# Head 0 of a retention layer with value and gate pieces in turns, and the loads of x's second quarter and second half issued later

## The chip, the cores and the metric

One NeuronCore of a Trainium2 chip runs the whole kernel. The metric is the device time of one execution in microseconds (us); every time in this text is such a time. The engines are TensorE (PE, with its weight loads PEld), VectorE (DVE), ScalarE (ACT), GpSimd (POOL) and SyncE (SP). SP, ScalarE and GpSimd each have a queue of their own for the loads that they issue (ACTq is ScalarE's, q10 in the lists of DMA queues; SP's is q1); the transfers share 16 DMA engines.

## What is computed

A trunk of two layers over 256 tokens of width 1024. Layer 0 is multi-scale retention with 4 heads, layer 1 is sliding-window attention; each is followed by a mixture of experts. The change touches only the first projections of layer 0:

```python
proj = x @ w_in                      # x: 256 x 1024, w_in: 1024 x 6144
q, k, v, g = jnp.split(proj, [RET_QK_WIDTH, 2 * RET_QK_WIDTH, 2 * RET_QK_WIDTH + RET_V_WIDTH], axis=-1)
q = rope(q.reshape(B, S, RET_HEADS, RET_DK), positions)
k = rope(k.reshape(B, S, RET_HEADS, RET_DK), positions) * (RET_DK ** -0.5)
...                                  # decayed scores times v, plus a state carried over chunks, normalised: o
return (jax.nn.silu(g) * o.astype(x.dtype)) @ w_out
```

Each head has 256 query and key columns and 512 value and 512 gate columns.

## The kernel before

**Split products.** Inputs are float32. Nearly every product is made of three in a faster format: ScalarE copies an operand rounded (its high part, `split_high`, `split_x_high`), VectorE subtracts to get the low part (`split_low`, `split_x_low`), and TensorE adds high times high, high times low and low times high. So each weight goes from HBM to a ring of 2048-column slots (`ring_low`), over ScalarE and VectorE into one of three buffers (`w_parts`), and then to TensorE.

**Pieces.** The weights of layer 0's retention come in pieces of 128 x 1024 values (512 KB), two to a slot. A head has 12 pieces (`HEAD_PIECES`): four for values, four for gates, four for queries and keys. For head 0 the order is value, gate, query and key (`HEAD_0`). A value or gate piece holds two of the eight 128-row blocks of the contraction, with all 512 columns; piece i of its kind needs exactly quarter i of x (`X_QUARTERS`, two blocks, 256 KB). It is 12 products of 128 x 512: 2 blocks, 2 halves of the tokens, 3 split products. Each kind has two accumulation banks, one for each half of the tokens.

**The start.** TensorE first does 20 products of no use (`KEEP_BUSY`, line 1065). Then `project_first_v` does the four value pieces: piece 0 from the raw float32 data (line 563) without any split, pieces 1 to 3 from split data (line 568); piece 1 and 2 are split in halves of 512 columns (`split_first_high`, `split_first_low`). It is quarter 0 that piece 0 uses, quarter 1 that piece 1 uses, and so on; the split of quarter 0 is made last. `project_vg(0, 2)` does the four gate pieces (line 594), `project_qk(0)` the four query and key pieces (line 536).

**What sets the order.** Each engine runs its own list, written out by hand, with semaphore waits. SP issues the weight loads in the order of the pieces, the first ones as 256 KB and 512 KB loads, then 1 MB ones; three small loads of positions and constants stand behind the third MB. ScalarE issues x in three loads (`X_LOADS`: quarter 0, quarter 1, then quarters 2 and 3 as one) before its first split. A split of piece p waits for its load, and from p = 3 on for the end of piece p - 3 (`w_used`). ScalarE copies finished value rows out of their banks (`copy_out`), signalled by `vg_done`; the query products reuse one bank of the values and one of the gates and wait for that. GpSimd issues its own loads (the decay, norm parameters, x's rows) once the last low part of x is made (`x_split_low` at 4), since the decay overwrites where x was staged.

Of the kernel before, what the change touches and what calls it, by code (L numbers as in the profile page):

```python
# [98 lines left out]
HEAD_0 = (1, 2, 0)  # L99
# [20 lines left out]
def build(nc, d, out):  # L120
    with ExitStack() as ctx:
# [151 lines left out]
        first_piece_in = [sem(f"first_piece_in{i}") for i in range(4)]  # L273
# [122 lines left out]
        def _(sp):  # L396
# [47 lines left out]

            first = d["w_ret_in"][HEAD_0[0]]
            for i in range(3):
                cols = slice(i * HALF, (i + 1) * HALF)
                sp.dma_start(ring_low[:, 0, cols], first[:, cols]).then_inc(first_piece_in[i], 16)
            sp.dma_start(ring_low[:, 0, 3 * HALF:], first[:, 3 * HALF:UNIT]).then_inc(loaded[0][0], 16)
            sp.dma_start(ring_low[:, 1, 0:PIECE], first[:, UNIT:UNIT + PIECE]).then_inc(first_piece_in[3], 16)  # L450
            sp.dma_start(ring_low[:, 1, PIECE:], first[:, UNIT + PIECE:]).then_inc(loaded[0][1], 16)

            for u in range(2, RET_UNITS):
# [3 lines left out]
                if m < len(HEAD_0):  # L457
                    src = d["w_ret_in"][HEAD_0[m]]
# [5 lines left out]
                if u == 2:  # L464
                    sp.dma_start(pos_i[:, 0:S], d["pos_row"].to_broadcast([P, S])).then_inc(trig_in, 16)
                    sp.dma_start(pos_i[:, S:S + TT], d["pos_col"]).then_inc(trig_in, 16)
                    sp.dma_start(cst[:, 0:C_IDENT], d["consts"][:, 0:C_IDENT]).then_inc(trig_in, 16)
# [43 lines left out]
        def _(pe):  # L511
# [10 lines left out]
            def in_piece(h, kind, i):  # L522
                return HEAD_PIECES * h + 4 * (HEAD_0.index(kind) if h == 0 else kind) + i


            def project_qk(h):
                for j in range(2):
# [4 lines left out]
                    for half in range(2):  # L532
                        w = piece(in_piece(h, 0, 2 * j + half), KT)
# [10 lines left out]
            def project_first_v():  # L544

                for i in range(4):
                    for k in range(2):
                        if i == 0:
                            if k == 0:
                                pe.wait_ge(xT_in[0], 16)  # L550
                            pe.wait_ge(first_piece_in[k], 16)
                        elif i < 3 and k == 0:
                            pe.wait_ge(x_split_low, i)
                            pe.wait_ge(first_low, i)
                        elif k == 0:
                            pe.wait_ge(x_split_low, i)
                            pe.wait_ge(w_low, i)
                        else:
                            pe.wait_ge(w_low, i)
                        for t in range(TT):  # L560
                            rows, bank = slice(t * P, (t + 1) * P), ps[:, vg_bank(0, 1, t), :]
                            if i == 0:
# [3 lines left out]
                            w = piece_of(i, 2)  # L566
                            for n, (a, b) in enumerate(SPLIT_PRODUCTS):
                                last = mm(bank, xT_parts[:, a, 2 * i + k, rows], w[:, b, k, :],  # L568
                                          start=False, stop=(i == 3 and k == 1 and n == 2))
                    last.then_inc(w_used, 1)  # L570

            def project_vg(h, j):

                def bank_free(t):
                    if h == 0:
                        if t == 0:
                            pe.wait_ge(x_split_low, X_QUARTERS)
                    elif j == 1 and t == 0:
# [8 lines left out]
                for i in range(4):  # L587
                    w = piece(in_piece(h, j, i), 2)
# [478 lines left out]
            project_first_v()  # L1067
            project_vg(0, 2)
# [26 lines left out]
        def _(act):  # L1095
# [8 lines left out]
            def split_high(p):  # L1104

                u = p // 2
                act.wait_ge(loaded[0][u % RET_RING], 16 * (u // RET_RING + 1))
# [1011 lines left out]
```

## Time and profile before

| | us |
|---|---|
| median of 3 executions | 565.75 |
| lowest, highest | 565.51, 567.16 |
| the profiled execution, its own time | 568.29 |
| its span, first to last instruction | 566.4 |
| TensorE busy in it | 541.1 (96%) |
| ScalarE, VectorE busy | 196.1 (35%), 286.3 (51%) |
| mean granted clock of TensorE | 0.981 |

The span is divided by the profile into busy time of each engine and the waits between. A wait is named by what released it. The chain of work that ended last is followed back from the last instruction. The granted clock is TensorE's: 1.00 is 2.4 GHz, 0.50 is 1.2 GHz. A busy time of TensorE is modelled and products overlap, so the pace of products is read from the length of a run of them, not from the duration of one.

### The profile page before, as it was taken

How to read it: one execution, taken by the hardware profiler on the slowest of the kernel's cores; microseconds unless marked ns; L12 is line 12 of the kernel's file. 1: busy time of each engine (PE TensorE's matmuls, PEld its weight loads, DVE VectorE, ACT ScalarE, POOL GpSimd, SP SyncE). 2: the span in 40 equal slices, each digit the busy share in tenths (PEclk: the TensorE clock that was granted, in tenths of full speed). 3: DMA queues.
4: the chain of work that ended last, by engine and by line, in shares of the span. 5: the costliest groups of instructions: out<-in, count | busy, mean ns of one | idle time of the engine just before them, and what ended most of it. 6: DMA issues, size and time to landing. Idle time of an engine off the chain costs nothing.

```text
span 566.4 us, 7341 instructions
## 1 busy us (share of the span) xinstructions
PE 541.1 (96%) x2827; PEld 357.7 (63%) x2827; DVE 286.3 (51%) x498; ACT 196.1 (35%) x331; POOL 48.7 (9%) x55
## 2 busy tenths in 40 slices
PE   7999999999999998999999997999999999999991
PEld 4899789799777887545433435976687545433430
DVE  2677767648638567322221128699767322222127
ACT  3563343444435445212111114357634212111112
POOL 0300000000000001070000044000001070000001
PEclk9999999999999998999999999899998999999997
DMA  8999544545435573599999999991350599999921
GB/s 292 407 414 399 181 138 164 184 148 159 164 124 190 181 277 141 203 393 425 421 426 422 426 422 237 277 374 58 117 181 1 190 393 425 421 426 424 426 118 74
DMA packets 23171, 153.53 MB, mean 271 GB/s; under 512 B 2960, under 2 KB 3248, under 8 KB 5216
## 3 DMA queue, kind: packets, MB, share of 16 engines
q1 hardware_dynamic: 21520, 145.10, 67.5%
q0 software_dynamic: 1040, 6.26, 2.9%
q10 hardware_dynamic: 576, 1.70, 1.0%
q8 instruction: 23, 0.38, 0.3%
q14 instruction: 12, 0.10, 0.0%
HBM read 152.00 MB, written 1.05 MB: 270 GB/s over the span
## 4 chain that ended last, share of the span: by engine, by line
PE 87%; DVE 6%; ACT 2%; issue 2%; DMA 1%; DVEq 0%; SPq 0%; ACTq 0%
PE ps L751 20%; PE ps L594 14%; PE ps L773 10%; PE ps L536 8%; PE ps L822 5%; PE ps L921 5%; PE ps L784 5%; PE ps L660 4%; PE ps L671 3%; PE ps L1005 2%; PE ps L568 2%; DMA ring_low<-in_w_ret_in 1%; PE ps L721 1%; PE ps L761 1%; DVE z L1786 1%
## 5 line engine op out<-in xcount | busy, mean ns | idle before, releaser
L1381 DVE TENSOR_TENSOR ret_parts<-ring_low,ret_parts 128x1024 fp32r<-128x1024 f32 x61 | 74.6, 1224 | 64.7 <-ACT ret_parts L1110 64.5
L751 PE MATMUL ps<-ring_low,moe_work 128*64 128x512 f32 x400 | 100.2, 594 | 0.0
L1110 ACT ACTIVATE ret_parts<-ring_low 128x1024 fp32r<-128x1024 f32 x61 | 64.6, 1059 | 95.6 <-PE ps L594 50.6
L594 PE MATMUL ps<-ret_parts 128*128 128x512 f32 x336 | 78.8, 394 | 0.0
L594 PEld LDWEIGHTS ps<-ret_parts 128*128 128x128 f32 x336 | 62.9, 188 | 14.0 <-issue 1.0
L751 PEld LDWEIGHTS ps<-ring_low,moe_work 128*64 128x64 f32 x400 | 31.1, 137 | 54.0 <-issue 53.3
L1268 ACT ACTIVATE moe_parts<-ps 128x512 fp32r<-128x512 f32 x32 | 19.1, 597 | 122.1 <-PE ps L773 122.1
L1758 DVE TENSOR_TENSOR moe_parts<-ps,moe_parts 128x512 fp32r<-128x512 f32 x32 | 22.1, 692 | 75.5 <-ACT moe_parts L1268 75.5
L536 PE MATMUL ps<-ret_parts 128*128 128x256 f32 x384 | 46.7, 283 | 0.0
L536 PEld LDWEIGHTS ps<-ret_parts 128*128 128x128 f32 x384 | 46.3, 192 | 0.1
L773 PE MATMUL ps<-ring_low,moe_work 128*64 128x512 f32 x176 | 43.8, 598 | 0.0
L1975 POOL TENSOR_TENSOR rstd<-var_eps,minus_half 128x1 f32<-128x1 f32 x16 | 12.0, 747 | 354.0 <-DVE var_eps L1566 200.6
L660 PE MATMUL ps<-ret_parts,ret_y 128*128 128x512 f32 x156 | 36.6, 394 | 0.2 <-DVE ret_parts L1381 0.2
L751 PE MATMUL ps<-ring_high,moe_work 128*64 128x512 f32 x112 | 35.7, 592 | 0.0
L822 PE MATMUL ps<-moe_parts 128*128 128x256 f32 (+1 forms) x192 | 33.4, 333 | 2.0 <-DVE moe_parts L1706 1.9
L784 PE MATMUL ps<-moe_parts 128*128 128x512 f32 x128 | 34.6, 407 | 0.6 <-DVE moe_parts L1758 0.6
L822 PEld LDWEIGHTS ps<-moe_parts 128*128 128x128 f32 x192 | 29.0, 201 | 8.6 <-issue 3.2
L660 PEld LDWEIGHTS ps<-ret_parts,ret_y 128*128 128x128 f32 x156 | 29.1, 188 | 7.0 <-DVE ret_parts L1381 0.6
L921 PE MATMUL ps<-swa_parts 128*128 128x512 f32 (+1 forms) x144 | 30.7, 371 | 0.0
L1729 DVE TENSOR_SCALAR moe_work<-ps,ln_cols 128x256 f32<-128x256 f32 (+1 forms) x24 | 15.1, 633 | 25.6 <-PE ps L822 25.6
L784 PEld LDWEIGHTS ps<-moe_parts 128*128 128x128 f32 x128 | 22.5, 188 | 8.6 <-DVE moe_parts L1758 3.1
L1255 ACT ACTIVATE moe_work<-ps,ln_cols 128x256 f32<-128x256 f32 (+1 forms) x24 | 15.2, 636 | 34.5 <-PE ps L822 34.5
(218 smaller groups left out, 635.6 us busy)
## 6 DMA issues: line engine op xcount, KB each, us to landing
ring_low<-in_w_moe_in SPq DMA_DIRECT2D x50, 1024.0 KB, 10.3
ring_low<-in_w_ret_in SPq DMA_DIRECT2D x22, 1024.0 KB, 11.6
ring_low<-in_w_moe_out SPq DMA_DIRECT2D x22, 1024.0 KB, 11.4
ring_high<-in_w_moe_in SPq DMA_DIRECT2D x14, 1024.0 KB, 10.5
ring_high<-in_w_moe_out SPq DMA_DIRECT2D x10, 1024.0 KB, 9.4
ring_low<-in_w_ret_out SPq DMA_DIRECT2D x8, 1024.0 KB, 4.9
ln_rows<-in_ln_rows POOLq DMA_DIRECT2D x4, 1024.0 KB, 12.5
ring_low<-in_w_swa_in SPq DMA_DIRECT2D x3, 1024.0 KB, 16.6
```

The costliest lines, as they stand in the source:

```text
L536: last = mm(ps[:, j, half * S:(half + 1) * S], w[:, b, k, :], xT_parts[:, a, k, :], start=(k == 0 and n == 0), stop=(k == KT - 1 and n == 2))
L594: last = mm(ps[:, vg_bank(h, j, t), :], xT_parts[:, a, 2 * i + k, t * P:(t + 1) * P], w[:, b, k, :], start=(i == 0 and k == 0 and n == 0), ...
L660: last = mm(ps[:, 2 * t + n, :], yT_parts[:, a, k, t * P:(t + 1) * P], w[:, b, 0, n * BANK:(n + 1) * BANK], start=(k == 0 and i == 0), sto ...
L751: last = mm(ps[e * SLOTS:(e + 1) * SLOTS, 4 + i % 2, :], xsT[:, half * KT // 2 + k, (2 * i + e) * SLOTS:(2 * i + e + 1) * SLOTS], w[e][:, ...
L773: last = mm(ps[e * SLOTS:(e + 1) * SLOTS, 6 + n, :], actT[:, f, e * SLOTS:(e + 1) * SLOTS], w[e][:, f, n * BANK:(n + 1) * BANK], start=(f ...
L784: last = mm(ps[:, 2 * t + n, :], onehotT[:, i, t * P:(t + 1) * P], y_parts[:, part, n * BANK:(n + 1) * BANK], start=(i == 0 and part == 0) ...
L822: return mm(ps[:, GATHER_BANK[q], 0:slots.stop - slots.start], x_parts[:, a, t, q % KT * P:(q % KT + 1) * P], onehot[:, t, slots], start=( ...
L921: last = mm(ps[:, (4, 0, 6)[part] + t, 0:n], swa_xT_parts[:, a, first + k, t * P:(t + 1) * P], w[:, b, k, :], start=(first + k == 0 and i ...
L1110: af(w_parts[:, p % SPLIT_BUFS, 0, :], ring_low[:, u % RET_RING, p % 2 * PIECE:(p % 2 + 1) * PIECE], ACT.Copy).then_inc(w_high, 1)
L1268: af(y_parts[:, 0, n * BANK:(n + 1) * BANK], ps[:, 6 + n, :], ACT.Copy)\
L1381: tt(w_parts[:, b, 1, :], ring_low[:, u % RET_RING, p % 2 * PIECE:(p % 2 + 1) * PIECE], w_parts[:, b, 0, :].bitcast(F32), ALU.subtract).th ...
L1758: tt(y_parts[:, 1, cols], ps[:, 6 + b, :], y_parts[:, 0, cols].bitcast(F32), ALU.subtract)\
```

## The change

- The pieces of head 0 come in turns: value 0, gate 0, value 1, gate 1 and so on (`project_first_vg` takes the place of `project_first_v` and of `project_vg(0, 2)`). Odd pieces are gate pieces; pieces 2i and 2i + 1 both use quarter i of x. Query and key pieces follow as before.
- SP loads value piece 0 as two 256 KB loads, then each value and each gate piece as a 512 KB load, up to piece 7; the small loads stand behind piece 5. The ring's contents are the same bytes in another order.
- Only piece 1 is split in halves.
- ScalarE issues x's first quarter, then does a one-element activation (for which its table is loaded), then issues the second quarter; the load of quarters 2 and 3 is issued behind the split of piece 2. The quarters are split in the order 0, 1, 2, 3, the third behind piece 3, the fourth behind piece 5.
- The value rows are copied out behind piece 6 (`w_used` at 7), the gate rows behind piece 7.

```diff
-HEAD_0 = (1, 2, 0)
...
+            value, gate, query_key = (d["w_ret_in"][m] for m in (1, 2, 0))
+            for k in range(2):
+                cols = slice(k * HALF, (k + 1) * HALF)
+                sp.dma_start(ring_low[:, 0, cols], value[:, cols]).then_inc(first_piece_in[k], 16)
+            for u in range(4):
+                cols = slice(u * PIECE, (u + 1) * PIECE)
+                if u > 0:
+                    sp.dma_start(ring_low[:, u, 0:PIECE], value[:, cols]).then_inc(first_piece_in[1 + u], 16)
+                sp.dma_start(ring_low[:, u, PIECE:], gate[:, cols]).then_inc(loaded[0][u], 16)
...
+            def project_first_vg():
+
+                for p in range(8):
+                    i, j = p // 2, 1 + p % 2
+                    if p > 1:
+                        w = piece(p, 2)
                     for k in range(2):
-                        if i == 0:
+                        if p == 0:
                             if k == 0:
                                 pe.wait_ge(xT_in[0], 16)
                             pe.wait_ge(first_piece_in[k], 16)
...
+                        elif p == 1:
+                            w = piece_of(p, 2)
+                            pe.wait_ge(w_low if k else first_low, 1)
+                        if k == 0 and p > 0:
+                            pe.wait_ge(x_split_low, i + 1)
...
-                act.wait_ge(w_used, HEAD_PIECES * h + 4 * (j + 1 if h > 0 else j))
+                act.wait_ge(w_used, HEAD_PIECES * h + 4 * (j + 1) if h > 0 else 6 + j)
...
+            load_x(0)
+            act.wait_ge(pool_const, 2)
+            af(silu_first[:, :], minus_half[:, :], ACT.Copy)
+            load_x(1)
+            split_x_high(0)
+            split_first_high(0)
+            split_first_high(1)
             split_x_high(1)
...
+            split_high(2)
+            load_x(2)
+            split_high(3)
             split_x_high(2)
...
+                if p == 3:
+                    split_x_high(3)
                 if p == 7:
+                    copy_out(0, 1, 0)
+                    copy_out(0, 1, 1)
                     rotary_tables()
...
-            split_x_low(1)
-            split_first_low(1, 0)
-            split_first_low(1, 1)
-            split_x_low(2)
-            split_first_low(2, 0)
-            split_first_low(2, 1)
-            split_x_low(3)
-            split_low(3)
-            split_x_low(0)
```

ScalarE at the start, before (z is where x is staged, ret_parts holds the split parts, first_piece_in and loaded are weights that have landed, xT_in the loads of x):

```order
L1160 DMA z<-in_x_cols 128x512 x2
L1160 DMA z<-in_x_cols 128x1024
L1144 ACT_TABLE_LOAD
L1144 ACTIVATE ret_parts<-z 128x512 [waits xT_in1]
L1155 ACTIVATE ret_parts<-ring_low 128x512 [waits first_piece_in2]
L1155 ACTIVATE ret_parts<-ring_low 128x512 [waits loaded0_0]
L1144 ACTIVATE ret_parts<-z 128x512 [waits xT_in2]
L1155 ACTIVATE ret_parts<-ring_low 128x512 [waits first_piece_in3] x2
L1144 ACTIVATE ret_parts<-z 128x512 [waits xT_in2]
L1110 ACTIVATE ret_parts<-ring_low 128x1024 [waits w_used,loaded0_1]
L1144 ACTIVATE ret_parts<-z 128x512 [waits xT_in0]
```

and now:

```order
L1152 DMA z<-in_x_cols 128x512
L1156 ACT_TABLE_LOAD
L1156 ACTIVATE silu_first<-minus_half 128x1 [waits pool_const]
L1152 DMA z<-in_x_cols 128x512
L1140 ACTIVATE ret_parts<-z 128x512 [waits xT_in0]
L1147 ACTIVATE ret_parts<-ring_low 128x512 [waits loaded0_0]
L1147 ACTIVATE ret_parts<-ring_low 128x512
L1140 ACTIVATE ret_parts<-z 128x512 [waits xT_in1]
L1106 ACTIVATE ret_parts<-ring_low 128x1024 [waits first_piece_in2]
L1152 DMA z<-in_x_cols 128x1024
L1106 ACTIVATE ret_parts<-ring_low 128x1024 [waits w_used,loaded0_1]
L1140 ACTIVATE ret_parts<-z 128x512 [waits xT_in2]
L1106 ACTIVATE ret_parts<-ring_low 128x1024 [waits w_used,first_piece_in3]
```

The last load of x moved from the third place to behind the split of piece 2, the second quarter behind the table load, and quarter 0 is split first instead of last.

TensorE from the second half of piece 0 on, before (line 563 is piece 0, line 568 pieces 1 to 3; the four pieces of line 594 and the query pieces of line 536 follow):

```order
L563 MATMUL ps<-ring_low,z 128x512 [waits first_piece_in1]
L563 MATMUL ps<-ring_low,z 128x512
L568 MATMUL ps<-ret_parts 128x512 [waits first_low,x_split_low]
L568 MATMUL ps<-ret_parts 128x512 x5
L568 MATMUL ps<-ret_parts 128x512 [waits w_low]
L568 MATMUL ps<-ret_parts 128x512 x5
L568 MATMUL ps<-ret_parts 128x512 [waits first_low,x_split_low]
L568 MATMUL ps<-ret_parts 128x512 x5
L568 MATMUL ps<-ret_parts 128x512 [waits w_low]
L568 MATMUL ps<-ret_parts 128x512 x5
L568 MATMUL ps<-ret_parts 128x512 [waits w_low,x_split_low]
L568 MATMUL ps<-ret_parts 128x512 x5
```

and now (line 564 is pieces 1 to 7; the query pieces of line 533 follow):

```order
L560 MATMUL ps<-ring_low,z 128x512 [waits first_piece_in1]
L560 MATMUL ps<-ring_low,z 128x512
L564 MATMUL ps<-ret_parts 128x512 [waits x_split_low,first_low]
L564 MATMUL ps<-ret_parts 128x512 x5
L564 MATMUL ps<-ret_parts 128x512 [waits w_low]
L564 MATMUL ps<-ret_parts 128x512 x5
L564 MATMUL ps<-ret_parts 128x512 [waits x_split_low,w_low]
L564 MATMUL ps<-ret_parts 128x512 x11
L564 MATMUL ps<-ret_parts 128x512 [waits x_split_low,w_low]
L564 MATMUL ps<-ret_parts 128x512 x11
L564 MATMUL ps<-ret_parts 128x512 [waits x_split_low,w_low]
L564 MATMUL ps<-ret_parts 128x512 x11
```

Piece 2 lost its half-way wait; each piece of line 564 waits for the quarter of x that it uses, which for pieces 3, 5 and 7 is one that the piece ahead has used already.

## Rows read from the trace of the kernel before

**Rows 1.** Chain that ended last, in time order: start us, us, what.
```profile
1.64 8.45 DMA ring_low<-in_w_ret_in
...
11.61 10.02 PE ps L568 x36
21.64 10.88 PE ps L594 x48
32.52 23.03 PE ps L536 x192
```

**Rows 2.** TensorE's waits, whole span: waiter, releaser: us in total, times, longest.
```profile
PE ps L703 <- DVE x_tok L1618: 3.6, 1, 3.6
PE ps L568 <- DVE ret_parts L1395: 2.1, 1, 2.1
PE ps L822 <- DVE moe_parts L1706: 1.9, 2, 1.0
PE ps L728 <- DVE chosen L1677: 1.2, 1, 1.2
```

**Rows 3.** Timeline, TensorE, start of the span: start us, us, engine, line.
```profile
5.57 3.94 PE L563 MATMUL ps<-ring_low,z 128*128 128x512 f32 x8
```

**Rows 4.** Windows: length, busy us of each engine, clock, DMA share, GB/s.
```profile
12.20:15.50 3.30, 3.30 (x9) 2.56 (x8) 3.21 (x6) 3.13 (x5) 0.00 (x0) 0.50 1.06 404
159.00:162.40 3.40, 2.65 (x17) 2.15 (x16) 1.69 (x2) 2.03 (x3) 0.00 (x0) 1.00 0.82 263
220.50:223.50 3.00, 3.00 (x14) 3.00 (x15) 1.46 (x7) 0.56 (x1) 0.00 (x0) 0.50 0.00 0
353.60:356.40 2.80, 2.80 (x15) 2.80 (x15) 0.88 (x2) 0.29 (x2) 0.60 (x1) 0.50 1.00 231
428.70:431.90 3.20, 3.20 (x17) 2.12 (x16) 2.27 (x11) 2.62 (x4) 0.00 (x0) 0.50 0.00 0
```

**Rows 5.** Timeline, ScalarE, first 15 us.
```profile
0.75 1.36 ACTq L1160 DMA_DIRECT2D z<-in_x_cols  x3
2.14 1.28 ACT L1144 ACT_TABLE_LOAD   x1 [2.14 <-issue]
8.32 0.63 ACT L1144 ACTIVATE ret_parts<-z 128x512 fp32r<-128x512 f32 x1 [4.89 <-DMA z<-in_x_cols]
10.11 0.63 ACT L1155 ACTIVATE ret_parts<-ring_low 128x512 fp32r<-128x512 f32 x1 [1.17 <-DMA ring_low<-in_w_ret_in]
10.95 0.63 ACT L1155 ACTIVATE ret_parts<-ring_low 128x512 fp32r<-128x512 f32 x1 [0.21 <-DMA ring_low<-in_w_ret_in]
...
13.81 1.04 ACT L1110 ACTIVATE ret_parts<-ring_low 128x1024 fp32r<-128x1024 f32 x1
```

**Rows 6.** DMA queues, 7 to 10.5 us: packets, MB, share of 16 engines.
```profile
DMA packets 517, 1.41 MB, mean 402 GB/s; under 512 B 63, under 2 KB 63, under 8 KB 517
...
q1 hardware_dynamic: 367, 0.91, 67.0%
q10 hardware_dynamic: 150, 0.50, 35.1%
```

**Rows 7.** Timeline, VectorE, first 17 us.
```profile
14.88 1.23 DVE L1381 TENSOR_TENSOR ret_parts<-ring_low,ret_parts 128x1024 fp32r<-128x1024 f32 x1
```

**Rows 8.** Timeline, ScalarE and its DMA queue, at 215 us.
```profile
214.93 1.06 ACT L1236 ACTIVATE moe_parts<-x_tok 128x1024 fp32r<-128x1024 f32 x1 [1.01 <-DVE x_tok L1589]
214.94 0.33 ACTq L1239 DMA_DIRECT2D swa_bias<-in_swa_bias  x1
```

**Rows 9.** DMA issues, 0 to 62 us: count, KB, median us to landing.
```profile
z<-in_decay POOLq DMA_DIRECT2D x1, 768.0 KB, 9.2
...
z<-in_x_cols ACTq DMA_DIRECT2D x1, 512.0 KB, 8.7
```

**Rows 10.** Page, part 6, whole span: the same columns.
```profile
ring_low<-in_w_ret_out SPq DMA_DIRECT2D x8, 1024.0 KB, 4.9
```

**Rows 11.** Timeline, ScalarE, copies of the value rows.
```profile
22.70 1.07 ACT L1124 ACTIVATE ret_work<-ps 128x512 f32<-128x512 f32 x2
```

More of the change, by code:

```diff
@@ L272, in build @@
         xT_in = [sem(f"xT_in{i}") for i in range(len(X_LOADS))]
-        first_piece_in = [sem(f"first_piece_in{i}") for i in range(4)]
+        first_piece_in = [sem(f"first_piece_in{i}") for i in range(5)]
         x_in = sem("x_in")
@@ L532, in project_qk @@
                     for half in range(2):
-                        w = piece(in_piece(h, 0, 2 * j + half), KT)
+                        w = piece(HEAD_PIECES * h + (0 if h else 8) + 2 * j + half, KT)
                         for k in range(KT):
@@ L551, in project_first_v @@
                             pe.wait_ge(first_piece_in[k], 16)
[L552 to L559, printed above, removed]
+                        elif p == 1:
[3 more added lines that the diff above has]
+                            pe.wait_ge(x_split_low, i + 1)
                         for t in range(TT):
-                            rows, bank = slice(t * P, (t + 1) * P), ps[:, vg_bank(0, 1, t), :]
-                            if i == 0:
+                            rows, bank = slice(t * P, (t + 1) * P), ps[:, vg_bank(0, j, t), :]
+                            if p == 0:
                                 last = mm(bank, x_staged[:, k, rows], ring_low[:, 0, k * HALF:(k + 1) * HALF],
@@ L574, in bank_free @@
                 def bank_free(t):
[L575 to L578, printed above, removed]
+                    if j == 1 and t == 0:
                         pe.wait_ge(vg_done, 4 * h)
@@ L587, in project_vg @@
                 for i in range(4):
-                    w = piece(in_piece(h, j, i), 2)
+                    w = piece(HEAD_PIECES * h + 4 * j + i, 2)
                     for t in range(TT):
@@ L1066, in _ @@
             last.then_inc(busy_done, 1)
-            project_first_v()
-            project_vg(0, 2)
+            project_first_vg()
             project_qk(0)
@@ L1106, in split_high @@
                 u = p // 2
-                act.wait_ge(loaded[0][u % RET_RING], 16 * (u // RET_RING + 1))
+                if p < 8 and p % 2 == 0:
+                    act.wait_ge(first_piece_in[1 + u], 16)
+                else:
+                    act.wait_ge(loaded[0][u % RET_RING], 16 * (u // RET_RING + 1))
                 if p >= SPLIT_BUFS:
@@ L1182, in _ @@
                     yT_high_part(h - 2)
-                if step == (8 if h > 0 else 4) and h < HR:
+                if step == 8 and 0 < h < HR:
                     copy_out(h, 1, 0)
@@ L1537, in _ @@
                     split_low(p + SPLIT_BUFS - 1)
+                if p == 3:
+                    split_x_low(3)
                 if 4 <= p < 7:
```

65 lines of the change are left out of this document (24 added, 41 removed).

## The prediction

> **What bounds the kernel now.** I read three views in this order. First the chain of work that ended last, in order of time: up to 10.09 us it is the load of a weight piece, then one ScalarE and one VectorE split, and from 11.61 us it is TensorE almost without a break [rows 1]. Then the list of what TensorE waited for over the whole span: of its 13 entries, the longest in rows 2, none names a load, and the second longest, 2.1 us, is the wait before line 568 [rows 2]. So what this change can be worth lies between the start and the end of head 0's value and gate pieces at 32.52 us (21.64 + 10.88 [rows 1]); everything behind is carried by TensorE and shifts with it. Then the windows with the granted clock: after the 2.1 us wait TensorE ran at half clock (0.50, 1.2 GHz) from about 12.2 to 15.5 us [rows 4].
>
> That makes the arithmetic of the start. Twelve products make a piece. Line 594 does 48 of them in 10.88 us, 2.72 us a piece; line 568 does 36 in 10.02 us where three pieces at 2.72 would take 8.16 [rows 1]. The 1.86 us on top are the half clock: 3.3 us or a little more at half speed lose 1.65, the rest are short waits. Nothing else is there to win: piece 0 begins at 5.57 us with x's first quarter and ends at 9.51 [rows 3], with loads that the change leaves where they were.
>
> **The change, part by part.**
>
> *Piece 1 becomes a gate piece that needs no second quarter of x.* Today piece 1 needs 256 KB of value weights (10.11), then 256 KB more (10.95), both split in halves [rows 5]. The new piece 1 needs the first gate piece, one 512 KB load at the same place of SP's queue, so the same bytes must be in as for the wait that ends at 10.95. What goes is the company: between 7 and 10.5 us ScalarE's queue moved 0.50 MB beside SP's 0.91 [rows 6], nearly all of it x's second half, which is now issued only later. The half is 0.52 MB; at the 402 GB/s of that stretch that is 1.3 us, so the piece lands at 10.95 - 1.3, some 9.6. Bounds: 8.6 (SP alone at full rate from the end of the second load on) and 10.5 (a third of the relief only). From there to the first product it took 11.61 - 10.11 = 1.50 us (half a split on ScalarE, half on VectorE, [rows 1, 5]) and will again: TensorE starts piece 1 at 11.1, bounds 10.1 and 12.0. Term: **-0.5 us**, bounds -1.5 and +0.4. The idle time before it falls from 2.1 to 1.6 us, bounds 0.6 and 2.5.
>
> *The clock.* Does TensorE still fall to 1.2 GHz? Before the half clock at 12.2 it was idle for 2.1 us; before another one, at 353 us, for 3.6; before the half clock of 220.5 to 223.5 for 1.2 and 1.0 us with little between; an idle time of 0.75 us (2.65 busy of 3.40 from 159 on) left the clock full [rows 2, 4]. A fourth fall, at 428.6, came among short products without a long pause; the start holds none such. The other three had over 2 us of idle time ahead, and 1.6 lies between 0.75 and 2.1, nearer to the bad row. Against that nearness: today the clock fell only at 12.2, 0.6 us after TensorE had begun again, and in the new start TensorE has by then worked twice as long after a pause three quarters as long. I take full clock, **-1.65 us**; bounds -1.65 and 0. This is the term that I trust least.
>
> *x's second quarter behind a table load.* Its issue moves from about 1.2 to about 2.6 us: the 1.28 us load [rows 5] and one tiny activation stand ahead. The table load itself sat in idle time (ScalarE's first work is at 8.32) and still does. The quarter landed by 8.3 [rows 5]; even the whole 1.4 us later it is there at 9.7, and ScalarE wants it only behind the two half splits, at about 10.7. Cost 0. ScalarE then does 10.7 to 11.3 (0.62), splits piece 2 from 11.25 for 1.04, VectorE takes 1.23 [rows 5, 7]: piece 2 is ready near 13.9 where piece 1 ends at 13.8. **+0.1 us.**
>
> *x's second half issued behind the split of piece 2.* A queued load goes out when the activation ahead of it has begun, not ended (214.94 beside 214.93 [rows 8]), so at 11.3 us. It is wanted by piece 4, which can start at 11.1 + 3 x 2.72 + 0.1 = 19.4. Between its landing and that start stand 0.6 (quarter split), 1.04 (split of piece 4, queued behind it on ScalarE), 1.23 on VectorE and 0.15: 3.0 us. It must land by 16.4, 5.1 us after issue. For how long it takes there are only distant rows: 4.8 us for the first quarter, 256 KB (0.75 to 5.57 [rows 3, 5]); 8.7 for these 512 KB today, behind two quarters of its own queue [rows 9]; 9.2 for GpSimd's 768 KB beside a busy SP queue, 4.9 for 1 MB later in the kernel [rows 9, 10]. It now has an empty queue ahead and SP's full one beside it. With half of 402 GB/s the 512 KB take 2.6 us. For the way there are 2.3 us (the 4.9 less 1 MB at 402) to 3.5 (the 4.8 less 256 KB at half of it): 4.9 to 6.1 in all. I take 5.4, nearer to the low end since the queues are running by then. That is 0.3 us too late: **+0.3 us**, bounds 0 and +3.6 (8.7 us).
> The Trainium skill, DMA: Bandwidth & Descriptors, section "Queues, rings and completion order", says that each DMA engine takes turns between the queues it has work for, packet by packet; by that rule, an equal share of packets of equal size would bring this half in about the 5.4 us that I take. The queues' shares today, 67% and 35% [rows 6], are not the equal turns of that rule, as SP's queue was alone for the last part.
>
> *Pieces in turns.* Same 84 products in pieces 1 to 7, same splits, 0 in TensorE's time. Per 2.72 us it takes 0.52 MB, half of what the queues bring. The value rows are now copied out at the end of piece 6 instead of under the gate pieces: split of piece 9 (1.04) and two copies (1.07) [rows 5, 11] stand between the end of piece 6 and the query product that overwrites the bank, 2.72 us later: 0.6 us of cover. Behind the copies the sine table load (1.28) and its work shift by 1.1 us; the split that they delay has over 1.5 us until piece 10. Cost 0, up to 1.1 if the cover is gone.
>
> *GpSimd.* It waits for the last of x's low parts (x's split of quarter 0 today, of quarter 3 now), which comes about 4 us later, and all its loads with it; the first wanted is the decay, 9.2 us in flight [rows 9], needed by head 0's mask, behind all the query products that begin at 32.52 today [rows 1]. Cost 0.
>
> *Two loads more on SP, 512 KB instead of 1 MB.* ScalarE waited 0.21 us for the second 256 KB load of piece 1 and not at all for the 512 KB load of piece 3 [rows 5], which had less time than the pieces have now. Cost 0.
> The Trainium skill, in the same page's section "Bandwidth", asks for loads of 1 MiB and more, and gives smaller ones a lower share of the peak. The trace speaks against it here: 256 and 512 KB loads, queued behind each other, moved 402 GB/s [rows 6].
>
> Sum: -0.5 - 1.65 + 0.1 + 0.3 = **-1.75**; I write 1.8. Span 566.4 to 564.6, the profiled execution's own 568.29 to 566.5. The median of the three runs is 565.75, 2.5 below the profiled one; from it, **564.0**. The three runs lie 1.65 us apart, as much as the clock term, so a median may hold that stretch or not.
>
> **Rivals.**
>
> 1. *The half clock stays.* For it: 1.6 us idle is nearer to 2.1 than to 0.75. Then only 0.5 is won and 0.1 lost; piece 4 would start at 21 and x's half is in time. **565.35.** Also the outcome if the median before did not hold the slow stretch.
> 2. *x's second half comes late, slower than before.* Place: ScalarE's wait for it, behind which the split of piece 4 is queued, and the same on VectorE. Price: with 8.7 us to landing it is there at 20.0, piece 4 starts at 23.0, 3.6 us late: 1.8 less 3.3 = 1.5 slower, **567.25**, and 568.9 if the clock falls in that wait, as it did after 3.6 us idle. It decides from a landing 7.2 us after issue; from there the gain is gone.
> 3. *The early bytes come faster than I think:* landing at 8.6, piece 1 at 10.1: **563.0**.
> 4. *Value copies hold up the query products:* up to 1.1, **565.1**.
> 5. *Small loads are slow:* at half of 402 GB/s the first gate piece takes 1.3 us longer (10.9), piece 1 starts at 12.4, and the clock falls surely: 0.8 slower, **566.55**. The skill's rule on load sizes, DMA: Bandwidth & Descriptors, would lead there.
>
> **How the numbers follow.** About 0.3% (1.7 us, so below 564.05 or above 567.45) is what a measurement of this kernel can tell from no change. Forecast 0.42 (563.2 to 564.9); rival 1 0.30; rival 2 0.14; rival 3 0.06; rival 4 0.05; rival 5 0.03. Faster: 0.25 of the forecast, rival 3, and 0.03 of the others: 0.34. Slower: two thirds of rival 2, 0.09. The rest, 0.57, is no change. Range: 562.9 to 567.0 leaves out about 0.04 below and the worse part of rival 2 above.
>
> **What would show it.** In the changed profile: TensorE's wait before line 564, 1.6 us and due to a VectorE split; its first product there at 11.1; granted clock 1.00 from 12 to 16 us; the 84 products of line 564 done in 19.6 us (19.04 at full clock, 0.4 of new waits, 0.2 as today), so the first query product (line 533) at 30.7 instead of 32.5; x's last load issued at 11.3, landed at 16.7; ScalarE waits for it by name for some us, TensorE for 0.3 at piece 4; no wait before line 533. Wrong: a first product later than 11.6, the clock at 0.5, or a TensorE gap of over 2 us near 19.

## The result, and the profile after

The changed kernel is slower. Over 14 executions of each, its median is 568.07 us (567.0 to 571.11) beside 566.2 us (565.51 to 567.65); the ratio is 1.0039 with a 95% interval of 1.0028 to 1.0050, which on 566.2 us is 2.2 us (1.6 to 2.8); the two medians themselves lie 1.9 apart. The forecast was 564.0, with a range of 562.9 to 567.0. One of the twelve executions of the kernel with x's second half at the front was slow, 633 us at a mean clock of 0.835; its median below, 569.06, counts it and would be 569.02 without, its ratio and groups leave it out.

| us | before | after |
|---|---|---|
| median | 566.2 | 568.07 |
| profiled execution, own time | 568.29 | 570.97 |
| its span | 566.4 | 569.2 |
| first query product (chain of waits) | 32.52 | 34.65 |

The timeline of TensorE of the changed kernel (start us, us, engine, line; line 560 is piece 0, line 564 pieces 1 to 7):

```profile
6.04 1.98 PE L560 MATMUL ps<-ring_low,z 128*128 128x512 f32 x4 [0.62 <-DMA z<-in_x_cols]
8.38 1.98 PE L560 MATMUL ps<-ring_low,z 128*128 128x512 f32 x4 [0.36 <-DMA ring_low<-in_w_ret_in]
11.31 8.44 PE L564 MATMUL ps<-ret_parts 128*128 128x512 f32 x36 [0.94 <-DVE ret_parts L1395]
21.86 12.78 PE L564 MATMUL ps<-ret_parts 128*128 128x512 f32 x48 [2.12 <-DVE ret_parts L1381]
```

These lines answer to [rows 1 to 3]. Piece 1 starts at 11.31 instead of 11.61, pieces 1 to 3 keep full speed, and then TensorE waits 2.12 us before piece 4, a wait that was not there. Pieces 4 to 7 take 12.78 us where they took 10.88. The windows (length, busy us of TensorE, weight loads, VectorE, ScalarE, GpSimd, then granted clock, share and GB/s of the DMA engines) say why:

```profile
12.00:15.50 3.50, 3.50 (x17) 2.88 (x16) 2.82 (x3) 1.52 (x2) 0.00 (x0) 1.00 1.06 397
19.80:21.80 2.00, 0.00 (x0) 0.00 (x0) 1.75 (x3) 2.00 (x3) 0.00 (x0) 1.00 1.06 429
22.20:25.60 3.40, 3.40 (x9) 2.64 (x8) 3.37 (x7) 0.77 (x1) 1.74 (x3) 0.50 1.02 424
```

Full clock where [rows 4] had half, an idle TensorE from 19.8 to 21.8 (the prediction had named a gap of over 2 us near 19 as a sign of being wrong), with ScalarE occupied all the time and VectorE for 1.75 us of 2, and half clock behind it. The chain that ended last names what all wait for:

```profile
9.90 1.15 ACT ret_parts L1147 x2
...
11.18 7.78 DMA z<-in_x_cols
...
19.51 1.05 ACT ret_parts L1106
...
20.59 1.24 DVE ret_parts L1381
...
21.86 12.78 PE ps L564 x48
34.65 23.03 PE ps L533 x192
```

The load of x's second half, issued at 11.18, landed at 18.95. On ScalarE (its DMA queue is ACTq) it looks so:

```profile
1.18 1.28 ACT L1156 ACT_TABLE_LOAD   x1 [1.18 <-PEq L2110]
1.25 0.38 ACTq L1152 DMA_DIRECT2D z<-in_x_cols  x1
...
11.18 0.34 ACTq L1152 DMA_DIRECT2D z<-in_x_cols  x1
11.47 2.04 ACT L1106 ACTIVATE ret_parts<-ring_low 128x1024 fp32r<-128x1024 f32 x2
18.98 0.63 ACT L1140 ACTIVATE ret_parts<-z 128x512 fp32r<-128x512 f32 x1 [5.46 <-DMA z<-in_x_cols]
19.51 1.99 ACT L1106 ACTIVATE ret_parts<-ring_low 128x1024 fp32r<-128x1024 f32 x2
...
32.99 1.07 ACT L1120 ACTIVATE ret_work<-ps 128x512 f32<-128x512 f32 x2
```

ScalarE had split pieces 2 and 3 by 13.5 and then stood 5.46 us before the quarter split, with the split of piece 4 queued behind it. That split begins 0.6 us after the landing and ends at 20.56, VectorE's part at 21.83, TensorE starts at 21.86. The list of issues (KB each, us to landing), answering to [rows 9]:

```profile
z<-in_x_cols ACTq DMA_DIRECT2D x1, 512.0 KB, 7.8
```

From the first query product on, both profiles run alike. The profiled spans differ by 2.8 us, 2.13 of them at this point; 0.7 more came later, where the half-clock stretches of the two executions differ in number and length, which no part of the change touches.

### The profile page after: what moved, and what is told of

It is laid out like the page before. It is cut to its first block, busy times and chain, and to the rows that moved or that the text cites. A ratio compares the mean times of both kernels' runs of the same rounds, so it can differ in the third digit from the quotient of the medians.

```text
span 569.2 us, 7344 instructions
## 1 busy us (share of the span) xinstructions
PE 544.4 (96%) x2827; PEld 358.9 (63%) x2827; DVE 285.9 (50%) x497; ACT 195.9 (34%) x331; POOL 48.7 (9%) x55
## 4 chain that ended last, share of the span: by engine, by line
PE 84%; DVE 7%; DMA 3%; ACT 3%; issue 2%; DVEq 0%; SPq 0%; ACTq 0%
PE ps L745 20%; PE ps L588 12%; PE ps L767 10%; PE ps L533 8%; PE ps L915 5%; PE ps L816 5%; PE ps L778 5%; PE ps L654 4%; PE ps L665 3%; PE ps L999 2%; PE ps L564 2%; DMA ring_low<-in_w_ret_in 1%; PE ps L715 1%; DMA z<-in_x_cols 1%; PE ps L755 1%
## 5 line engine op out<-in xcount | busy, mean ns | idle before, releaser
L588 PE MATMUL ps<-ret_parts 128*128 128x512 f32 x288 | 67.8, 394 | 0.0
L588 PEld LDWEIGHTS ps<-ret_parts 128*128 128x128 f32 x288 | 53.8, 188 | 12.2 <-issue 1.0
L533 PEld LDWEIGHTS ps<-ret_parts 128*128 128x128 f32 x384 | 46.3, 192 | 0.1
L816 PEld LDWEIGHTS ps<-moe_parts 128*128 128x128 f32 x192 | 27.8, 191 | 7.9 <-issue 3.7
L778 PEld LDWEIGHTS ps<-moe_parts 128*128 128x128 f32 x128 | 22.5, 188 | 8.6 <-DVE moe_parts L1758 3.1
L915 PEld LDWEIGHTS ps<-swa_parts 128*128 128x128 f32 x144 | 25.2, 207 | 3.7 <-DVE swa_parts L1812 0.2
```

The costliest lines, as they stand in the source:

```text
L533: last = mm(ps[:, j, half * S:(half + 1) * S], w[:, b, k, :], xT_parts[:, a, k, :], start=(k == 0 and n == 0), stop=(k == KT - 1 and n == 2))
L588: last = mm(ps[:, vg_bank(h, j, t), :], xT_parts[:, a, 2 * i + k, t * P:(t + 1) * P], w[:, b, k, :], start=(i == 0 and k == 0 and n == 0), ...
L778: last = mm(ps[:, 2 * t + n, :], onehotT[:, i, t * P:(t + 1) * P], y_parts[:, part, n * BANK:(n + 1) * BANK], start=(i == 0 and part == 0) ...
L816: return mm(ps[:, GATHER_BANK[q], 0:slots.stop - slots.start], x_parts[:, a, t, q % KT * P:(q % KT + 1) * P], onehot[:, t, slots], start=( ...
L915: last = mm(ps[:, (4, 0, 6)[part] + t, 0:n], swa_xT_parts[:, a, first + k, t * P:(t + 1) * P], w[:, b, k, :], start=(first + k == 0 and i ...
```

## The experiments

The questions were three: is the late half of x the whole loss, why did it take 7.8 us, and where did the expected gain of the clock go. All ratios are to the kernel before, timed on the same chip beside each.

### x's second half issued at the front again

```diff
             load_x(1)
+            load_x(2)
             split_x_high(0)
...
             split_high(2)
-            load_x(2)
             split_high(3)
```

> The changed kernel, with the load of x's second half issued right behind the second quarter's, at about 1.7 us as in the kernel before, instead of at 11.2. Theory (the loss is that load, which landed at 18.95 and held piece 4 until 21.86 and then let the clock fall): it lands before 12, piece 4 doesn't wait for it, no half clock after 20 us. It takes bandwidth from the first gate piece again, so that piece 1 starts near 12.0 and the clock falls there as before. First query product at about 33.0 (34.65 in the changed kernel, 32.52 before); median about 566.7. Rival (the turns of value and gate pieces themselves hold ScalarE and VectorE up): piece 4 still waits about 2 us, query products at 34.6, 568.

Measured: the wait before piece 4 is gone. All 84 products of line 564 stand in one run, to 33.38 on the chain:

```profile
12.42 20.97 PE L564 MATMUL ps<-ret_parts 128*128 128x512 f32 x84 [2.16 <-DVE ret_parts L1395]
```

But the median is 569.06, where the theory had 566.7, and the ratio 1.0039 (1.0022 to 1.0055). Five executions took 566.9 to 567.7 us, five 569.0 to 569.5 and one 571.4. The median lies in the upper group. The profiled execution (569.09) had half clock from 12.8 to 16.2 us:

```profile
12.80:16.20 3.40, 3.40 (x10) 2.64 (x9) 3.31 (x5) 2.40 (x3) 0.00 (x0) 0.50 1.05 385
```

Its query products begin at 33.38, 0.86 us behind the 32.52 of before; 0.81 of them are piece 1's later start (12.42 for 11.61). So the early issue gives the wait back as competition for the first gate piece, and about half of the executions take some 2 us more, a little over what a half-clock stretch costs at the start (10.02 less 8.40, the 36 products of line 568 with and without it, is 1.6).

### x's second half on SP's queue, behind the second gate piece

```diff
                 sp.dma_start(ring_low[:, u, PIECE:], gate[:, cols]).then_inc(loaded[0][u], 16)
+                if u == 1:
+                    sp.dma_start(x_staged[:, 4:8, :], d["x_cols"][:, 4:8, :]).then_inc(xT_in[2], 16)
...
-            load_x(2)
```

> The changed kernel, with the load of x's second half on SP's queue, behind the second gate piece, instead of on ScalarE's behind the split of piece 2. Theory: bytes arrive in the order in which pieces need them, the half lands at about 13.5, piece 1 starts at 11.3 as in the changed kernel, piece 4 at 19.8 without a wait, clock full all through the start; first query product at about 30.7, median 564.3, 1.9 below the kernel before. Rival (turns of pieces are to blame): query products at 34.6. Rival (the clock falls after the first pause in most executions anyway): span of the profile like that, median 565.5 to 566.

Measured: in the profile exactly that, on the chain of waits:

```profile
11.14 19.34 PE ps L566 x84
30.49 23.03 PE ps L535 x192
```

Only this one load moved, from ScalarE's queue at 11.2 us to SP's at 4.7, and the query products begin 4.2 us earlier than in the changed kernel's first profile, 2.5 earlier than in its second, which follows below. That settles the first question: the load was the loss, and the turns of pieces cost nothing that shows. The median, though, is 566.15, ratio 0.9997 (0.9987 to 1.0007): what the chain showed as 2 us better than [rows 1] was no gain at all beside the timed executions of before. The second rival had named such a median, with a half clock at the start of most executions as its cause. That fits badly: the profiled execution took 565.96 us at full clock from 12 to 30 us, and the slowest of the twelve took only 566.75, 0.8 more, where such a stretch costs 1.6. So it was the picture of before that had to be looked at.

### The kernel before and the changed one, profiled once more

> The kernel before, unchanged, profiled once more. Its profiled execution took 568.29 us, while the timed ones have a median of 566.2. Theory: the half clock from 12.2 to 15.5 us, which the forecast counted as 1.65 us to be won, is not there in most executions; then this profile shows 1.00 up to 16 us, the first query product near 30.9 instead of 32.5, and an own time near 566.2. If the half clock is always there, it stands here too, query products at 32.5, and the profile just costs 2 us.

> The changed kernel, unchanged, profiled once more. Its profiled execution took 570.97 us, its timed median is 568.07. Theory: x's second half comes late in every execution (piece 4 at 21.5 to 22, about 2 us of wait), but the half clock behind that wait is not there in most: then the first query product is at 32.8 instead of 34.65 and the own time near 568. If both are always there, 34.6 and 571.

Before, again, took 565.34 us; its chain, and its window of 12.2 to 15.5:

```profile
11.17 8.40 PE ps L568 x36
19.58 10.88 PE ps L594 x48
30.46 23.03 PE ps L536 x192
```

```profile
12.20:15.50 3.30, 3.30 (x16) 2.75 (x15) 3.20 (x5) 3.05 (x5) 0.00 (x0) 1.00 1.03 394
```

The clock is 1.00 where [rows 4] had 0.50, and the query products begin at 30.46, not 32.52. The 36 products take 8.40 us instead of 10.02. This second execution is itself 0.9 us below the median, with a mean clock of 0.987, so two profiles alone wouldn't say which start is the usual one. The timed executions say more: of the 95 of before that were timed beside the experiments (sets of 32, 23, 23 and 17), three took 568 us or more, as the first profile did. And 19 of them have the mean clock of the first profile, 0.981; they took 565.9 to 567.1 us, it took 568.29. So it seems that their half clock lay where it costs less than at the start. The execution that the forecast was read from looks like the rare one. The changed kernel, again, took 568.58:

```profile
11.11 7.77 DMA z<-in_x_cols
...
21.80 11.22 PE ps L564 x48
33.02 23.03 PE ps L533 x192
```

The load took 7.77 us again and TensorE waited 2.08 us, but pieces 4 to 7 need 11.22 us instead of 12.78: the half clock behind the wait is not the rule either. (Of its 14 timed executions, three took 569.9 to 571.1, the profiled one among them, and eleven at most 568.6.) 33.02 less 30.46 is 2.56 us, beside 2.2 in the timed ratio. The typical loss is the wait and little else.

### The wait before piece 4 filled with products

```diff
                 for p in range(8):
                     i, j = p // 2, 1 + p % 2
+                    if p == 4:
+                        for _ in range(18):
+                            mm(ps[:, 7, 0:2 * P], ones, tri_ones[:, :], start=True, stop=True)
```

> The changed kernel, with 18 more of the 128x256 products that nobody reads ahead of piece 4, 0.107 us each at full clock, 1.9 us in all: they fill TensorE's wait for x's second half and change nothing of its landing. Theory (the loss is 2.1 us of wait plus 1.7 us of half clock that this wait brings): piece 4 starts at 21.9 as in the changed kernel, but at full clock, query products at 33.0, median 1.6 below the changed kernel, 566.4. If the half clock came for another reason, it stays at 0.50 from 22 to 25.6 and the time stays at 568.

Measured in the timeline of TensorE:

```profile
11.18 8.48 PE L567 MATMUL ps<-ret_parts 128*128 128x512 f32 x36 [1.28 <-DVE ret_parts L1398]
19.50 2.14 PE L547 MATMUL ps<-tri_ones 128*128 128x256 bf16 x18
21.39 11.17 PE L567 MATMUL ps<-ret_parts 128*128 128x512 f32 x48
```

The fillers (line 547) leave no gap, the clock stays full (1.00 from 22.2 to 25.6 us), and piece 4 starts at most 0.4 us earlier than in the changed kernel's profiles. The median is 568.26, ratio 1.0033 (1.0022 to 1.0045), an interval that covers the changed kernel's 1.0039: no gain that can be told from none, where 1.6 us were expected. The miss agrees with the second profiles: what the fillers protect from is not there in most executions, and the wait that they fill is the cost. What the fillers may have taken away is the tail: none of their nine executions took over 569.04.

### SP's later loads held back

```diff
+            sp.wait_ge(xT_in[2], 16)
             for u in range(4, RET_UNITS):
```

> The changed kernel, with SP's loads from the ninth piece on (the 1 MB ones) held back until x's second half has landed. Question: why that load took 7.8 us, with no byte moved in its first 2.8 us. If it is the loads that SP has issued later or issues beside it (the 1 MB ones), it lands 2 to 3 us earlier, at about 16.5, and piece 4 waits little: query products about 32, median 565.5. If it is the 2 MB that SP had already issued by 8.7 us, it lands at most 1 us earlier, and the median is within 1 us of the changed kernel's.

Measured: x's half takes 6.9 us to land instead of 7.8.

```profile
z<-in_x_cols ACTq DMA_DIRECT2D x1, 512.0 KB, 6.9
```

Its first packet still moves only at about 14.6, 3.5 us after the issue at 11.08 (the expectation had counted 2.8 without a byte), though SP issued nothing between 8.6 and 17.9. Piece 4 starts at 20.85, query products at 32.02, median 567.77, ratio 1.0027 (1.0016 to 1.0038). The 1 MB loads that SP otherwise issues from 8.7 us on thus cost some 0.9 us of the 7.8. In the changed kernel's queues one sees the same: from 11 to 14.3 us

```profile
DMA packets 683, 1.31 MB, mean 396 GB/s; under 512 B 279, under 2 KB 397, under 8 KB 683
...
q1 hardware_dynamic: 683, 1.31, 103.9%
```

and nothing on q10 (ScalarE's queue), then from 14.3 to 18.9

```profile
q1 hardware_dynamic: 366, 1.37, 75.1%
q10 hardware_dynamic: 144, 0.52, 28.7%
```

In the middle of that, from 15 to 17 us, the two queues share evenly:

```profile
q10 hardware_dynamic: 102, 0.41, 51.8%
q1 hardware_dynamic: 124, 0.40, 50.4%
```

### SP's queue short when x's half is issued

```diff
                 if u > 0:
                     sp.dma_start(ring_low[:, u, 0:PIECE], value[:, cols]).then_inc(first_piece_in[1 + u], 16)
+                if u == 2:
+                    sp.wait_ge(x_split_high, 2)
                 sp.dma_start(ring_low[:, u, PIECE:], gate[:, cols]).then_inc(loaded[0][u], 16)
```

> The changed kernel, with SP's queue held before the third gate piece until x's second quarter is split (about 11.6 us, when ScalarE issues x's second half). Question: what keeps that load's first byte for 3 us after its issue. Theory (the loads that SP has issued before it stand ahead of it, though on another queue): with only 2.6 MB issued instead of 4.2 and nearly all of it moved, its first byte comes within 1.5 us, it lands before 16.5, piece 4 waits less than 0.5 us, median about 566.3. Rival (a load issued in the midst of the kernel takes 3 us to its first byte whatever stands ahead): first byte at about 14.5 as now, landing 17 to 18, median 567 to 568.

Measured: issued at 11.04, first packets at 12.0, 1.0 us after issue instead of 3.5. Between 12 and 13 us q10 is busy:

```profile
q10 hardware_dynamic: 40, 0.16, 58.9%
```

Piece 4 waits 0.45 us:

```profile
11.17 8.50 PE L566 MATMUL ps<-ret_parts 128*128 128x512 f32 x36 [1.10 <-DVE ret_parts L1397]
20.12 11.22 PE L566 MATMUL ps<-ret_parts 128*128 128x512 f32 x48 [0.45 <-DVE ret_parts L1383]
```

The median is 566.88, ratio 1.0010 (0.9996 to 1.0024), 1.2 us better than the changed kernel by the medians. The landing still came only at 17.2, 0.7 later than expected. SP's loads of positions and constants, many small packets, now move beside it, and the DMA engines moved only 254 GB/s from 12 to 17 us; that the one causes the other is likely, but not shown.

The first byte was the question. It doesn't take 3 us whatever stands ahead, as the rival had it: it depends on what SP's queue has been given. With SP held from 8.6 us on, SP had issued 4.3 MB by 11 us, 2.1 MB of it not yet moved, and the first packet came after 3.5 us. Here it had issued 2.6 MB, with 0.4 MB not yet moved, and the packet came after 1.0 us. But the edit changed two things. It also put the three small loads behind x's half, which in the changed kernel were ahead of it; they are the likely source of most of the 279 packets under 512 bytes above, and q10 starts about when that stream ends (none from 14.7 to 14.9 us). Which of the two counts, this run doesn't tell apart. Nor did x's half stand behind all of the older loads: at its first packet, at 14.6 us with SP held, 0.7 MB of the 4.3 were still to move.

The changed kernel's first profile has two more loads that were issued beside a busy SP queue. ScalarE issued one of 640 KB (`swa_bias`) at 217.07 with 0.6 MB left in SP's queue; its first packet came after 1.0 us. GpSimd issued one of 768 KB (the decay) at 23.86 with nearly 5 MB left, nearly all in 1 MB loads; its first packet came after 3.7 us, though only 20 of the 209 packets that moved until then were under 8 KB. So a long wait for the first byte comes without small packets too, if GpSimd's queue may stand for ScalarE's, and it doesn't grow with all that is left. Both speak for the amount as the cause, and neither proves it.

### A filled pause where the half clock was frequent

The kernel with x's half at the front, and 20 fillers of the same kind ahead of piece 1 (`if p == 1`).

> As the run with x's second half issued at the front, with 20 more of the 128x256 products that nobody reads (0.107 us each at full clock, 2.1 us) ahead of piece 1, where that kernel is idle for 2.2 us. There the twelve executions fell into two groups, five at 566.9 to 567.7 and six at 569.0 to 569.5. Theory: the groups are executions without and with a half clock behind that pause (1.65 us); with the pause filled all lie in the lower group, median 567.3. Rival: the groups have another cause, and they stay, median about 568 to 569.

Measured: eleven executions from 566.6 to 568.4, median 567.58, ratio 1.0024 (1.0015 to 1.0033); none at 569, so the upper group is gone. In its timeline the fillers (line 547) close the pause, and the seven pieces keep full speed:

```profile
10.04 2.35 PE L547 MATMUL ps<-tri_ones 128*128 128x256 bf16 x20
12.40 19.35 PE L567 MATMUL ps<-ret_parts 128*128 128x512 f32 x84
```

The 84 products take 19.35 us, with half clock they took 20.97. This is the one kernel of the study in which the clock's fall was frequent enough to move a median.

### The first gate piece in two loads, and the second quarter on SP's queue too

```diff
+                if u == 0:
+                    sp.dma_start(ring_low[:, 0, PIECE:PIECE + HALF], gate[:, 0:HALF]).then_inc(first_piece_in[5], 16)
+                    sp.dma_start(ring_low[:, 0, PIECE + HALF:], gate[:, HALF:PIECE]).then_inc(loaded[0][0], 16)
```

> x's second half on SP's queue behind the second gate piece (as in the run of that name), and the first gate piece as two loads of 256 KB, each half split as it lands. Theory: the chain to piece 1 is load, half split, half split, so its first half counts, not the whole piece: it lands at about 9.2 instead of 9.7, piece 1 starts at 10.6 instead of 11.1, query products at 29.9, median 565.6, 0.5 below the kernel before. Rival (more small loads in the busy queue cost what they win): as with the whole load, 566.15.

> The same kernel as the run with the first gate piece in two loads, timed again beside the one with the second quarter on SP's queue: its ratio to the kernel before was 0.9989 with an interval that ends at 1.0. If it is 0.5 to 0.8 us faster, it is so again, 565.6 beside 566.2 to 566.4; if that was chance, it is within 0.2 us of the kernel before.

Both runs are of one kernel. Measured, with x's second half on SP's queue as above: 565.62 and, timed again, 565.54; ratios 0.9989 (0.9978 to 1.0000) and 0.9982 (0.9973 to 0.9991). Piece 1 starts as expected:

```profile
10.36 19.57 PE ps L570 x84
29.93 23.03 PE ps L539 x192
```

Then the second quarter as well:

```diff
+                    sp.dma_start(x_staged[:, 2:4, :], d["x_cols"][:, 2:4, :]).then_inc(xT_in[1], 16)
...
-            load_x(1)
```

> The kernel with x's second half on SP's queue and the first gate piece in two loads, and now x's second quarter on SP's queue too, behind the first gate piece; only the first quarter is left on ScalarE's. Theory (every byte that is not needed for piece 1 delays it): 256 KB less ahead of the gate piece, 0.6 us at 402 GB/s, so piece 1 starts at about 9.9 instead of 10.4 and query products at 29.4; median 565.2, 1.0 below the kernel before. Bound: piece 0 ends near 9.6, so more than 0.8 can't be won. Rival: the second quarter isn't in the way, no change, 565.6.

Measured: median 565.02 over seven executions, ratio 0.9973 (0.9962 to 0.9985), the fastest of all. On the chain TensorE goes from piece 0 to piece 1 without a wait:

```profile
6.38 3.70 PE ps L567 x8
10.08 19.30 PE ps L571 x84
29.38 23.03 PE ps L540 x192
```

Piece 0 itself is 0.7 us later than in the kernel before (6.38 for 5.66 in its second profile), since x's first quarter landed later; what is won is the whole pause behind it.

### The kernel before with x's loads in SP's order

```diff
                 sp.dma_start(ring_low[:, 0, cols], first[:, cols]).then_inc(first_piece_in[i], 16)
+                if i == 1:
+                    sp.dma_start(x_staged[:, 2:4, :], d["x_cols"][:, 2:4, :]).then_inc(xT_in[1], 16)
...
+            sp.dma_start(x_staged[:, 4:8, :], d["x_cols"][:, 4:8, :]).then_inc(xT_in[2], 16)
             sp.dma_start(ring_low[:, 1, 0:PIECE], first[:, UNIT:UNIT + PIECE]).then_inc(first_piece_in[3], 16)
...
-            for i, (first, end) in enumerate(X_LOADS):
+            for i, (first, end) in enumerate(X_LOADS[:1]):
```

> The kernel before, value pieces first, with x's second quarter on SP's queue behind piece 0's weights and x's second half behind piece 1's; only the first quarter is left on ScalarE's. Question: does the gain of the best run (565.0) come from the turns of value and gate pieces or only from x's loads standing in SP's order? Theory (turns count: piece 1 then needs 256 KB of x less, so 0.6 us less of loads, and piece 2 512 KB less): piece 1 starts near 10.6 instead of 10.1, piece 2 waits up to 1 us for its half of x, query products at 30.2 to 30.6, median 565.8 to 566.2. Rival (only the order of the loads counts): query products at 29.4, median 565.0.

Measured: median 565.59, ratio 0.9984 (0.9972 to 0.9995); piece 1 at 10.35 and a second pause before piece 2. The chain names its weights there, which are queued behind x's half and land at 12.05:

```profile
3.83 8.22 DMA ring_low<-in_w_ret_in
...
13.57 5.72 PE ps L571 x24
...
30.18 23.03 PE ps L539 x192
```

Query products are at 30.18, 0.8 later than in the run with the turns and the same loads (29.38). The order of the loads alone gives 0.9 us over before, the turns some 0.6 more; the two intervals overlap, so the second figure rests on the profiles more than on the times.

## Why the prediction was wrong

**Where the end is set.** Right: in the profiles everything behind the query products shifted with them, but for 0.7 us, and the loss lies in the pieces of line 564. Piece 0, which was to stay where it was, starts at 6.04 and 6.05 instead of 5.57 and 5.66, since x's first quarter lands later; that cost nothing, as piece 1 waits longer for its gate piece.

**Piece 1, -0.5.** Mis-sized. The gate piece landed at 9.9 (9.8 in the second profile) where 9.6 was forecast, so taking away x's half did help, but the comparison was with one slow execution. In the second profile of before the first half of value piece 1 is split from 9.67:

```profile
9.67 0.63 ACT L1155 ACTIVATE ret_parts<-ring_low 128x512 fp32r<-128x512 f32 x1 [0.85 <-DMA ring_low<-in_w_ret_in]
```

and piece 1 starts at 11.17, beside 11.31 and 11.22 after. The term is 0 to -0.3, typically about 0: a whole gate piece without x's half lands when half a value piece with it did. That x's half does take room there is shown by the run with it at the front, where piece 1 starts at 12.42.

**The clock, -1.65.** This step failed. The term's condition came true (1.00 from 12 to 15.5 us), and the size of a stretch was right (10.02 less 8.40 is 1.62), yet nothing was won. The half clock of [rows 4] is absent from the second profile of before, and the run with x's half on SP's queue had 2 us on the chain over the first profile and nothing over the median; with the times at equal mean clock above, they say that it is absent from most executions. The text had noted that the profiled execution stood 2.5 us above the median and that the three runs differed by 1.65, and then subtracted the stretch from the median all the same; only rival 1 held, in its last sentence, that the median might not have it. Of the 1.65 the measured value is 0.

**x's second quarter behind a table load, 0.** Right in its cost, wrong in its mechanism: its issue moved not at all. ScalarE issued it at 1.25, while the table load ran.

**Piece 2, +0.1.** Right in size: pieces 1 to 3 took 8.50 us in the second profile, 8.40 before. Its working has a gap: from 11.25, 1.04 and 1.23 make 13.5, not 13.9. VectorE began this part only at 12.55, behind the low part of x's second quarter, and had it at 13.8.

**x's second half, +0.3.** This step failed too, and it made the loss. Issue (at 11.2 for 11.3) and the work behind the landing (2.9 us for 3.0) were as worked out; the time to landing was 7.8 and 7.77 us where 5.4 was taken from 4.9 to 6.1, with 8.7 as the outer bound. It brought 2.1 us. Rival 2, with a chance of 0.14, named the place and the mechanism. Its price came out by other terms: by its own working a landing after 7.8 us costs 2.4 more than one after 5.4 and gives 0.65 slower; only without the 0.5 and the 1.65 that it set against that would it have said 2.8, beside 2.2 measured.

The estimate took half of the rate and an empty queue of its own. The first was right: from 15 to 17 us the two queues shared evenly, 51.8% for q10 and 50.4% for q1 of the changed kernel. The second was not, as the run with SP's short queue shows: an empty queue of ScalarE's was no empty way. So the way, which the prediction put at 2.3 to 3.5 us on top of 2.6 for the bytes, took 5.2 (7.8 less 2.6), 3.5 of it before the first packet. The Trainium skill, DMA: Bandwidth & Descriptors, section "Queues, rings and completion order", has each DMA engine take turns between the queues it has work for. The even shares from 15 to 17 us agree with it. In the 3.5 us before the first packet nothing of the load moved beside SP's; whether the DMA engines had it as work by then, and so whether the turns failed or had not begun, no trace shows.

**Value copies, GpSimd, small loads, all 0.** Right. The copies run at 32.99, line 533 has no wait, GpSimd's first load went out 6.8 us later (23.86 for 17.02, where 4 were forecast) and nothing behind waited for it, and the early 512 KB loads moved 395 GB/s from 7 to 10.5 us.

**The sum.** In the second profiles, 0 for the first piece, 0 for the clock, 0.1 for pieces 1 to 3, 2.1 for the wait, and 0.3 that no term had, as pieces 4 to 7 take 11.22 us behind the wait and 10.88 before: 2.5 to 2.6 us, beside a timed 2.2 (1.6 to 2.8). What the 0.3 are is not shown. That the first profiles also differ by 2.13 at this point is in part luck: each has a half-clock stretch, at different places, and they cancel.

## What to carry to other kernels

Before a term is subtracted from a median, see that it is in the executions of the median: a profiled execution 2.5 us above it needs a second profile before anything is read from it. A load that is issued late, to keep it out of the way, can still wait for what another queue has been given, here 3.5 us with 2 MB or more left; put it in the queue that has the backlog, at the place where its bytes are wanted. Here that took away the whole wait. When loads set the start, the gain is in the bytes ahead of the first split product: here 256 and 512 KB less made 0.5 to 1.4 us beside the kernel with only x's second half on SP's queue.

## What was unexpected of the hardware

- A load on ScalarE's empty queue had its first packet after about 3.5 us in four profiles, when SP had issued 4.3 MB or more and moved 2.2, and after 1.0 us when SP had issued 2.6 MB and moved the same 2.2. Stopping SP after 8.6 us didn't shorten it. Whether the bytes or the small packets among them count, and where in the path the load waits, is not shown.
- ScalarE issued a load at 1.25 us that stands in the program behind a table load (1.18 to 2.46) and an activation (2.48). The issue at 11.18 too went out ahead of the split of piece 2, behind which it is written (11.47). In both rows an issue overtook work that its engine had still to run.
- Half clock behind a pause is a matter of the execution. In the changed kernel, with pauses ahead of piece 4 of 2.12 and 2.08 us, it came in one of two profiles. In before it came in the profile with a pause of 2.1 us ahead of piece 1 and not in the one with 1.4. With 2.2 us in the kernel with x's half at the front it seems to have come in about half of eleven executions, and with the pause filled in none of eleven. For the timed ones this is inferred from two groups whose middles lie 2 us apart, since they have no clock of the start by themselves.
